# Ordering a token's two expert results by expert number, gathering one of them early, and shorter row lists, in an encoder layer with a mixture of experts

**Profiler page.** The page is one execution under the profiler, slowest core; times in us unless marked ns, Lnnn a source line. Parts: engine busy times, 40 slices in busy tenths (PEclk is TensorE's granted clock), DMA queues, the critical chain, the costliest instruction groups (busy, mean ns, idle before and its releaser), DMA issues.

```text
span 1177.0 us, 14610 instructions
## 1 busy us (share of the span) xinstructions
PE 1090.4 (93%) x4914; PEld 680.7 (58%) x4915; DVE 450.8 (38%) x703; ACT 287.7 (24%) x366; POOL 408.7 (35%) x381
## 2 busy tenths in 40 slices
PE   7999999999999999999999599997999997798890
PEld 5888888888788888888876343332333332232230
DVE  5999999544365235432122531100111110011005
ACT  6323232213354243432231301110111110010012
POOL 5454575455685344554552001110121111111010
PEclk9999999999999999999999789998999998999895
DMA  6223322222323133222249879999999999999975
GB/s 231 97 82 108 107 72 107 107 87 92 107 107 108 70 144 107 89 99 107 73 177 416 322 294 426 426 425 428 426 428 425 426 427 428 427 428 426 419 289 220
DMA packets 35311, 287.99 MB, mean 245 GB/s; under 512 B 6784, under 2 KB 6928, under 8 KB 16336
## 3 DMA queue, kind: packets, MB, share of 16 engines
q1 hardware_dynamic: 28400, 273.66, 57.6%
q0 software_dynamic: 6304, 11.84, 2.7%
q10 hardware_dynamic: 576, 2.10, 0.4%
HBM read 283.36 MB, written 15.73 MB: 254 GB/s over the span
## 4 chain that ended last, share of the span: by engine, by line
PE 75%; DMA 16%; issue 3%; POOL 3%; DVE 2%; ACT 0%; SPq 0%; POOLq 0%; ACTq 0%; DVEq 0%
PE mm L400 15%; PE mm L401 15%; PE mm L399 15%; PE mm L617 15%; DMA ew<-in_w 14%; PE mm L629 9%; POOL w_lo L929 2%; PE tr L598 1%; POOL sqv_sum L971 1%; PE st L607 1%; PE st L524 1%; DVE x_back L1492 1%; DMA got<-ys 1%; DMA xg<-hs,row_x 1%; DMA xt<-in_xT 1%
## 5 line engine op out<-in xcount | busy, mean ns | idle before, releaser
L929 POOL TENSOR_TENSOR w_lo<-w_raw,w_hi 128x512 fp32r<-128x512 f32 x216 | 281.7, 1337 | 243.8 <-ACT w_hi L693 243.8
L617 PE MATMUL mm<-ew,xgT 128*64 128x512 f32 x1152 | 262.6, 598 | 2.1 <-issue 1.6
L399 PE MATMUL mm<-h_hi,w_hi 128*128 128x512 f32 x576 | 225.4, 391 | 0.0
L400 PE MATMUL mm<-h_lo,w_hi 128*128 128x512 f32 x576 | 224.3, 389 | 0.0
L401 PE MATMUL mm<-h_hi,w_lo 128*128 128x512 f32 x576 | 224.3, 389 | 0.0
L629 PE MATMUL mm<-ew,eactT 128*64 128x512 f32 x576 | 141.8, 638 | 32.1 <-DMA ew<-in_w 31.1
L617 PEld LDWEIGHTS mm<-ew,xgT 128*64 128x64 f32 x1152 | 79.7, 137 | 155.1 <-issue 154.9
L1480 DVE TENSOR_TENSOR eup<-mm,esig 128x256 f32<-128x256 f32 x36 | 15.3, 425 | 399.2 <-ACT esig L878 399.2
L1162 DVE SCALAR_TENSOR_TENSOR tr<-zb_pad,par,tr 128x512 f32<-128x512 f32 x232 | 154.8, 752 | 0.0
L693 ACT ACTIVATE w_hi<-w_raw 128x2048 fp32r<-128x2048 f32 x54 | 103.2, 1912 | 114.2 <-PE mm L401 112.3
L399 PEld LDWEIGHTS mm<-h_hi,w_hi 128*128 128x128 f32 x576 | 108.2, 188 | 23.4 <-issue 0.7
(11 more groups left out here) (265 smaller groups left out, 1177.3 us busy)
## 6 DMA issues: line engine op xcount, KB each, us to landing
ew<-in_w SPq DMA_DIRECT2D x93, 2048.0 KB, 29.3
w_raw<-in_stream SPq DMA_DIRECT2D x54, 1024.0 KB, 4.8
ew<-in_w SPq DMA_DIRECT2D x12, 512.0 KB, 9.2
w_raw<-in_stream SPq DMA_DIRECT2D x4, 512.0 KB, 9.0
xt<-in_xT SPq DMA_DIRECT2D x4, 512.0 KB, 8.6
x1T<-in_xT POOLq DMA_DIRECT2D x1, 2048.0 KB, 10.5
xs<-x_tok SPq DMA_DIRECT2D x8, 256.0 KB, 6.9
hs<-h SPq DMA_DIRECT2D x4, 512.0 KB, 5.3
```

The source lines that it names most:

```text
L399: nc.tensor.matmul(acc[:, :], w_hi[s][:, j, k, :], hi[:, k, :], start=(k == 0), stop=False)
L400: nc.tensor.matmul(acc[:, :], w_hi[s][:, j, k, :], lo[:, k, :], start=False, stop=False)
L617: last = nc.tensor.matmul(mm[s][0][j * SLOTS:(j + 1) * SLOTS, :], xgT[:, k, s * SLOTS:(s + 1) * SLOTS], ew13[w][k // 4][:, k % 4, j, :], s ...
L929: last = TTo(w_lo[s][:, :, at_k, :], w_raw[s][:, :, at_k, :], w_hi[s][:, :, at_k, :].bitcast(F32), ALU.subtract)
```

**Timings so far.**

| | before |
|---|---|
| time, median of 3 | 1178.27 us (1178.09 to 1179.32) |
| profiled execution | 1178.87 us, span 1177.0 us |
| TensorE busy | 1090.4 us (93%) |
| VectorE busy | 450.8 us (38%) |
| ScalarE busy | 287.7 us (24%) |
| GpSimd busy | 408.7 us (35%) |
| read from and written to DRAM | 283.36 MB and 15.73 MB, 254 GB/s over the span |
| chain that ended last | TensorE 75%, DMA 16%, issue 3%, GpSimd 3%, VectorE 2% |

**Task.**

```python
x = x + mixer_block(x, ...)
x = x + hier_moe(rms_norm(x, norm_ffn), ...)
return rms_norm(x, norm_final)

def hier_moe(h, ...):
    g_idx = argmax(group_logits)                       # one group of 8 experts
    top_logit, top_idx = lax.top_k(exp_logits, TOP_K)  # two experts of it
    top_w = jax.nn.softmax(top_logit, axis=-1) * g_p
    ...
    # each expert: its tokens' rows, padded to whole blocks
    yb = (jax.nn.silu(xe @ w1[e]) * (xe @ w3[e])) @ w2[e]
    y = segment_sum(yb * slot_w, slot_tok)             # a token's two rows, weighted
```

**Change tried.**

- A token's two results are ordered by expert number: the row of `ys` is 512 * (1 if this expert has the higher number of the two) + token, and the two weights are swapped to suit (`higher`, `swap`).
- Two new entries of the table, `T_LOW`, count the stored items of all experts but the last. When these are stored, the first rows (`got[0]`, of the lower-numbered expert) are loaded and added to `x_back`; the second rows are loaded when all is stored, two tiles from the sync engine's queue and two from ScalarE's. The tiles `got` move from region R0 to R1.
- A square root of one column on ScalarE stands ahead of its wait for the last store.
- Within an item's 64 partitions, slot i * 8 + e of each half of 32 stands on partition e * 4 + i (before, slot b * 8 + a on partition a * 8 + b).
- `row_x` comes from a product with (token - 512), plus 512 in one step; `row_y` from a second product with its own list, and TensorE waits for that list. The tables `slot_of`, `half_of` and `spread` and their matmul go, and so do two matmuls (`WARM_ROWS`) ahead of the wait for the table.

```diff
...
         gfin_sb = at("gfin_sb", [P, D], F32, R7 + 16 * KB)
-        got = [[at(f"got{k}{t}", [P, D], F32, R0 + 4 * KB * (k * TT + t)) for t in range(TT)] for k in range(2)]
+        got = [[at(f"got{k}{t}", [P, D], F32, R1 + 4 * KB * (k * TT + t)) for t in range(TT)] for k in range(2)]
         junk = at("junk", [P, D], F32, R0 + 32 * KB)
...
-        gathered = [sem(f"gathered{t}") for t in range(TT)]
+        gathered = [[sem(f"gathered{k}{t}") for t in range(TT)] for k in range(2)]
...
+            def get(engine, k, t):
+                row = k * T + t * P
+                engine.dma_start(got[k][t][:, :], ys[row:row + P, :]).then_inc(gathered[k][t], 16)
+            low = [sp.value_load(tab[0:1, T_LOW + s:T_LOW + s + 1], min_val=16, max_val=8 * ITEMS + 16) for s in range(2)]
+            sp.wait_ge(S["m13_done"], ended(E - 3))
+            for h in range(2):
+                sp.wait_ge(w13_ld[1][h], landed(E // RING13))
+            for s in range(2):
+                sp.wait_ge(y_st[s], low[s])
+            for t in range(TT):
+                get(sp, 0, t)
             sp.wait_ge(S["all_stored"], 1)
-            for t in range(TT):
-                sp.dma_start(got[0][t][:, :], ys[t * P:(t + 1) * P, :]).then_inc(gathered[t], 16)
+            for t in (0, 2):
+                get(sp, 1, t)
             for t in range(TT):
...
             last.then_inc(S["logits_ps"], 1)
-            pe.wait_ge(S["spread_set"], 1)
-            nc.tensor.matmul(mm[1][0][:, 0:RUN], spread[:, :], cst[:, C_SLOT:C_SLOT + RUN],
-                             start=True, stop=True).then_inc(S["slots_ps"], 1)
             pe.wait_ge(S["hot_ready"], 1)
...
             for a in range(2 * TT):
-                last = nc.tensor.matmul(st[1][:, 0:RUNS], is_q[:, a, :], is_item[:, a, :],
+                last = nc.tensor.matmul(st[1][:, 0:RUNS], is_q[:, a, :], is_x[:, a, :],
                                         start=(a == 0), stop=(a == 2 * TT - 1))
             last.then_inc(S["rows_ps"], 1)
+            pe.wait_ge(S["found_ready"], 2)
             for s in range(2):
...
-            for _ in range(WARM_ROWS):
-                nc.tensor.matmul(mm[0][1][:, :], ident, cst[:, 0:T], start=True, stop=True)
             pe.wait_ge(S["tab_ready"], 1)
...
-            act.wait_ge(S["slots_ps"], 1)
-            act.wait_ge(S["preset_done"], 6)
-            for part, s in ((slice(0, SLOTS), 0), (slice(SLOTS, P), 1)):
-                slots = mm[1][0][part, 0:RUN].rearrange("p (i s) -> p s i", s=2)
-                A(slot_of[part, :], slots[:, s, :], ACT.Copy).then_inc(S["slots_ready"], 1)
-                A(half_of[part, :, :], slots, ACT.Copy, scale=2.0, bias=float(s)).then_inc(S["slots_ready"], 1)
             act.wait_ge(S["exp_wanted"], 1)
...
+            A(small[:, 3:4], eps_ln, ACT.Sqrt)
             act.wait_ge(S["all_stored"], 1)
-            for t in range(TT):
-                act.dma_start(got[1][t][:, :], ys[T + t * P:T + (t + 1) * P, :]).then_inc(gathered[t], 16)
+            for t in (1, 3):
+                act.dma_start(got[1][t][:, :], ys[T + t * P:T + (t + 1) * P, :]).then_inc(gathered[1][t], 16)
             for t in range(TT):
...
                 V.memset(zero, 0.0).then_inc(S["preset_done"], 1)
-            V.tensor_copy(spread[:, :].rearrange("p (s a b) -> p s a b", s=2, b=8),
-                          ident.rearrange("p (s b a) -> p s a b", s=2, b=8)).then_inc(S["spread_set"], 1)
-            for part, s in ((slice(0, SLOTS), 0), (slice(SLOTS, P), 1)):
-                TS(to_128[:, part].rearrange("p (a b) -> p a b", b=8),
-                   cst[:, C_Q:C_Q + SLOTS].rearrange("p (b a) -> p a b", b=8), float(s * SLOTS), None, ALU.add)\
-                    .then_inc(S["preset_done"], 1)
-            dve.wait_ge(S["preset_done"], 6)
+            for s in range(2):
+                for h in range(0, SLOTS, 32):
+                    TS(to_128[:, s * SLOTS + h:s * SLOTS + h + 32].rearrange("p (e i) -> p e i", i=4),
+                       cst[:, C_Q + h:C_Q + h + 32].rearrange("p (i e) -> p e i", i=4), float(s * SLOTS), None, ALU.add)\
+                        .then_inc(S["preset_done"], 1)
+            dve.wait_ge(S["preset_done"], 8)
             dve.wait_ge(S["logits_ps"], 1)
...
-            step(TTo(value8, cst[:, C_TOK:C_TOK + 8], pos8, ALU.subtract))
             step(TTo(is_item[:, :, :], over(cst[:, C_ITEM:C_ITEM + RUNS], [P, 8, RUNS], 1), over(item8, [P, 8, RUNS], 2),
                      ALU.is_equal))
-            step(TTo(is_item[:, :, :], is_item[:, :, :], over(value8, [P, 8, RUNS], 2), ALU.mult))
+            for k in range(2):
+                at_k = slice(k * TT, (k + 1) * TT)
+                last = TTo(is_x[:, at_k, :], is_item[:, at_k, :],
+                           over(cst[:, C_TOK + TT:C_TOK + 2 * TT], [P, TT, RUNS], 2), ALU.mult)
+            step(last)
             step(TTo(is_q[:, :, :], over(to_128[:, :], [P, 8, P], 1), over(q8, [P, 8, P], 2),
...
             step(TTo(owner, over(iend, [P, ITEMS, E], 1), over(cst[:, C_ITEM:C_ITEM + ITEMS], [P, ITEMS, E], 2), ALU.is_le))
-            dve.wait_ge(S["slots_ready"], 4)
             dve.wait_ge(S["rows_ps"], 1)
-            step(TTo(filled[:, :], st[1][:, 0:RUNS], slot_of[:, :], ALU.add))
-            step(TS(past[:, :], filled[:, :], float(T), -float(T), ALU.is_ge, ALU.mult))
-            step(TTo(row_x[:, :], past[:, :], filled[:, :], ALU.add))
+            step(TS(row_x[:, :], st[1][:, 0:RUNS], float(T), None, ALU.add))
             dve.sem_inc(S["rows_ready"], 1)
+            for k in range(2):
+                last = TTo(higher[:, k, :], eidx[k][:, :], eidx[1 - k][:, :], ALU.is_gt)
+            step(last)
+            step(STT(value[:, :, :], higher[:, :, :], float(T), over(cst[:, C_TOK:C_TOK + TT], [P, 2, TT], 1),
+                     ALU.mult, ALU.add))
+            step(TTo(is_item[:, :, :], is_item[:, :, :], over(value8, [P, 8, RUNS], 2), ALU.mult))
+            dve.sem_inc(S["found_ready"], 1)
...
             step(TS(tab[:, T_END:T_END + E], iend, 1.0, None, ALU.add))
+            for s in range(2):
+                step(TS(lowf[:, s:s + 1], iend[:, E - 2:E - 1], 0.5, 0.25 - 0.5 * s, ALU.mult, ALU.add))
+            step(TS(lowf[:, :], lowf[:, :], ROUND, None, ALU.add))
+            step(TS(lowf[:, :], lowf[:, :], -ROUND, None, ALU.add))
+            step(TS(tab[:, T_LOW:T_LOW + 2], lowf[:, :], 16.0, None, ALU.mult))
             step(V.tensor_copy(tab[:, T_N:T_N + 1], tabf[:, 0:1]))
...
             dve.wait_ge(S["rows_ps"], 2)
-            step(STT(row_y[:, :, :].rearrange("p s i -> p (s i)"), mm[1][1][:, 0:2 * RUNS], 2.0,
-                     half_of[:, :, :].rearrange("p s i -> p (s i)"), ALU.mult, ALU.add))
+            for j in range(2):
+                part = slice(j * SLOTS, (j + 1) * SLOTS)
+                last = TS(row_y[part, :, :].rearrange("p s i -> p (s i)"), mm[1][1][part, 0:2 * RUNS],
+                          2.0, float(4 * T + j), ALU.mult, ALU.add)
+            step(last)
             dve.sem_inc(S["rows_ready"], 1)
...
             step(TTo(wgt[1][:, :], wgt[1][:, :], wgt[0][:, :], ALU.mult))
+            step(TTo(swap[:, :], wgt[1][:, :], wgt[0][:, :], ALU.subtract))
+            step(TTo(swap[:, :], swap[:, :], higher[:, 0, :], ALU.mult))
+            step(TTo(wgt[0][:, :], wgt[0][:, :], swap[:, :], ALU.add))
+            step(TTo(wgt[1][:, :], wgt[1][:, :], swap[:, :], ALU.subtract))
...
             dve.wait_ge(S["x_back_ld"], 16)
-            for t in range(TT + 1):
-                if t < TT:
-                    dve.wait_ge(gathered[t], 32)
-                    for k in range(2):
+            for k in range(2):
+                for t in range(TT + k):
+                    if t < TT:
+                        dve.wait_ge(gathered[k][t], 16)
+                        if k:
+                            dve.wait_ge(S["first_added"], t + 1)
                         STT(x_back[:, t, :], got[k][t][:, :], wgt[k][:, t:t + 1], x_back[:, t, :], ALU.mult, ALU.add)\
                             .then_inc(S["both_added"] if k else S["first_added"], 1)
-                        if k == 0:
-                            dve.wait_ge(S["first_added"], t + 1)
-                if t:
-                    dve.wait_ge(S["final_root"], t)
-                    V.reciprocal(rstd[:, t - 1:t], rstd[:, t - 1:t]).then_inc(S["final_inv"], 1)
-                    dve.wait_ge(S["final_inv"], t)
-                    STT(x_back[:, t - 1, :], x_back[:, t - 1, :], rstd[:, t - 1:t], gfin_sb[:, :], ALU.mult, ALU.mult)\
-                        .then_inc(S["fin_ready"], 1)
+                    if k and t:
+                        dve.wait_ge(S["final_root"], t)
+                        V.reciprocal(rstd[:, t - 1:t], rstd[:, t - 1:t]).then_inc(S["final_inv"], 1)
+                        dve.wait_ge(S["final_inv"], t)
+                        STT(x_back[:, t - 1, :], x_back[:, t - 1, :], rstd[:, t - 1:t], gfin_sb[:, :], ALU.mult, ALU.mult)\
```

(17 more changed lines are left out.)

**Forecast.** Bound: DMA engines fully busy streaming expert weights, then the tail behind that stream. Routing 0 and tail -4.2 us: 1178.3 - 4.2 = 1174.1 us, range 1170.8 to 1177.6; faster 0.76, same 0.13, slower 0.11.

**Effect.** Run time went down by 0.57%.

| | before | after |
|---|---|---|
| time, median | 1178.26 us (1178.09 to 1179.32, 4 runs) | 1171.00 us (1170.75 to 1173.4, 4 runs) |
| profiled execution, span | 1177.0 us | 1168.9 us |
| ratio after / before | | 0.9943, 95% interval 0.9928 to 0.9957 |

The change made the kernel faster: the medians lie 7.3 us apart, and the ratio of 0.9943 is 0.57%, 6.7 us. That is inside the range, 0.2 us above its lower end, and more than the 4.2 us forecast. Three marks split the difference of the two spans, 8.1 us: the first expert matmul, the end of TensorE's last wait for weights, and the end of the span.

A forecast was written before the change was run, and what follows sets the result against it.

The forecast's parts named there:

- The weight stream: Loading of expert weights from 700 us on: DMA engines fully busy at 425 GB/s, end fixed by when the first buffer frees.
- strongest way to a slower kernel: New slots on fewer DMA engines: weight loading two per cent, 8 us, longer, giving about 1182 us; slower had chance 0.11.
- The tail: After the last expert's stores: first rows loaded and added early, about -4.2 us.
- Four additions of 1.3 us: Final VectorE chain of twelve passes: four passes, 5.2 us, leave it because first rows are added by about 1157.
- 0.5 us given back in waits: Final VectorE chain: about 0.5 us comes back as waits for the square root between passes.
- the charge for the last store beside the early loads: End of kernel: last store and loads share queues with the early loads, charged at 0.5 us.
- The routing: Before the first expert matmul: moves little, 0 us, give or take 1 us.
- three short steps gone: Path to the first gather: three steps of about 0.2 us leave it, some 0.5 us.
- a slack used up by new ones: Eight steps join ahead of the table and four behind it, just using up 2.5 us of slack before first rows arrive.
- a lower clock for longer: Start of the first item: without two extra matmuls, TensorE may run at a lower clock a little longer; no separate size.

**Why the prediction had the direction right and the place wrong.**

**The main cause.** The kernel is faster because of the new slot layout. The layout alone, put into the kernel before, took 1171.16 us, as much as the whole change (both have a ratio of 0.9943 to before); the changed kernel with the old layout took 1178.42 us, a ratio of 0.9996 (0.9985 to 1.0007). Between the first expert matmul and TensorE's last wait for weights lie 428.5 us in the kernel before and 422.1 in the changed one, in the same bytes. Everything else in the change is worth nothing that these runs can show.

**How the layout acts.** The experts' rows are gathered and scattered by lists in which empty slots are skipped. The 1024 assignments fill 36 items (the count of the result stores in the profile), 28 of 64 slots in the mean. With the old layout slots 0 to 31 of an item fall on every second group of four partitions. The runs agree with an assignment in which a DMA engine serves a group of four partitions and the group 32 behind it: then these rows lie on half of the engines, while the weight loads lie on all 16. A third layout, with eight slots running on one such pair of groups, took 1186.80 us and 434.8 us in that stretch. The traces give the mean of the 16 engines and not each one, so the assignment itself is inferred; what they show beside the times is a share of 0.43 to 0.51 for the twelve microseconds from 1136 to 1148 us with the old layout, as if half of the engines had run out of work, where with the new one the loads ran out within 8 us. TensorE stood 31.1 and 30.7 us waiting for weights ahead of the third matrix in the two kernels with the old layout, 24.3 to 27.5 in the three with the new one, and 35.3 with the third layout. The Trainium skill, in "DMA: Bandwidth & Descriptors", section "The descriptor swizzle", gives for a transfer to 128 partitions engine = 8 * (partition >> 6) + ((partition >> 2) & 7), so that engine 0 writes partitions 0 to 3 and 32 to 35; the three layouts agree with it for these lists of rows, with 1178.42, 1171.00 and 1186.80 us. The same page of the Trainium skill, in "Why a DMA increments its semaphore by 16 and not by 1", says that the engines of one DMA finish independently and that only the full 16 mean that all has landed; the longer waits for weights agree with that.

**The weight stream (the step that failed).** The prediction read a DMA share of 1.01 at 425 GB/s and took the length of the stream as fixed, to be moved only by its start. The start does move the stream's end, but the layout sets its length. From the issue of the first reload of a weight buffer to the last wait for weights it took 423.6 us in the kernel before and 423.3 in the changed kernel with the old layout; 417.5 in the changed kernel, 417.3 with the layout alone and 417.4 with the new layout and the first rows loaded late; and 430.2 with the third layout. So the change moved the start by 0.45 us (693.07 to 692.62) and shortened the stream by 6.1 us, a term that the prediction had put at nothing. A mean share of 1.01 in mid-stream says that there was work for every engine, not that each had work that was wanted next: with several loads outstanding, engines without rows can run ahead into later loads while TensorE waits for the others. That this is what happens is inferred from the share at the stream's end. The prediction had seen that the layout bears on this stream, and set it down as its strongest way to a slower kernel, with the sign turned round: the old layout was the uneven one. The trace of the kernel before held the hint, in the long half share at the end of the stream. That the time came out inside the range is therefore luck: without the new layout the changed kernel took 1178.42 us, above the range, and the gain came from a term that the forecast did not have.

**The tail (the right mechanism, mis-sized).** Four additions of 1.3 us were to leave the chain, with 0.5 us given back in waits and 0.5 us to shared queues, -4.2 us in all. VectorE's chain became 5.3 us shorter, from 16.45 to 11.1 us, and the second rows needed 4.6 us from their issue to the first addition, where 4.9 were forecast. The mis-sized term is the charge for the last store beside the early loads: these 2 MB, on another queue than the store, were issued 1.15 us ahead of it, and the loads behind that store started 7.05 us after its issue instead of 2.9. That costs 4.1 us where 0.5 were charged, and the tail gave 1.6 us. With the early loads moved behind the last store this time was 2.7 us, and with the new layout but without early loads 2.7 us as well, so the loads and not the layout delay the store. Whether the store waits in the DMA engines or in memory the runs do not tell.

**The routing (about nothing, as forecast, but with another clock).** The prediction had 0 us, give or take 1, with three short steps gone, a slack used up by new ones, and perhaps a lower clock for longer without two extra matmuls. The first rows arrived 0.9 us earlier, at 685.55 us, and the first expert matmul started 0.1 us earlier, at 687.98: eight more steps ahead of the table and four behind it used up the slack, and the transposes of the first rows took 1.97 us instead of 1.27. In the three other runs with these routing steps, two of them with another layout, the first expert matmul came at 688.34 to 688.84 us, so the routing gained nothing and lost up to 0.8 us. In all four executions without the two matmuls the granted clock at 685 to 687 us was 0.50, that is 1.2 GHz, behind 2.87 to 3.69 us of idle time, and the transposes took 1.97 us. In the two with them it was 1.00, that is 2.4 GHz, behind 1.92 and 1.46 us of idle time, and the transposes took 1.27 and 1.09 us. In the first item this did not make the clock lower than before: at 688 to 700 us it was 0.92 in the changed kernel and 0.89 in the kernel before. With the layout alone it was 1.00 throughout; there the first buffer was loaded again 0.95 us earlier than in the changed kernel and the last wait for weights ended 1.1 us earlier, which makes up for its tail, 26.8 us from the last store to the end against 25.8. No run changed the two matmuls alone.

**What to carry to other kernels.**

Where a gather or scatter skips empty rows, lay the filled slots so that the first few already touch every DMA engine; a mean share of the DMA engines near 1 does not show that they are evenly loaded, and a share that stays near one half for long while loads are still outstanding (twelve microseconds here, with the old layout) is a hint that they are not. A load issued early beside the last store can delay that store by nearly as much as it hides: price the store behind the bytes that go ahead of it.

**What the runs showed that was not expected.**

An indirect store of one item, 2.7 to 2.9 us from issue to the loads that wait for it when nothing else moves, took 7.05 us behind 2 MB of direct loads from another queue, 7.2 us with the old layout (1149.55 to 1156.73), and 7.6 us with the third (1158.35 to 1165.92). Which partitions hold the filled rows of a gather changed the time of a whole kernel from 1171.0 to 1186.8 us, with the same bytes and, in mid-stream, the same 425 to 426 GB/s.
